# Sample states in 32-partition quarters: row tiles for the updates, column tiles for the numerators

### What is the reference?

```
C_t = f_t C_{t-1} + i_t k_t v_t^T            # each prompt chunk, each sample sequence
h~_t = q_t^T C_t / max(|q_t . n_t|, exp(-m_t))
num  = s @ v + w_inter * (q @ C)             # s: scores within the chunk
kw   = k * w_state
C_new = decay * C + kw^T @ v                 # per head 512 x 512
```

### Which lines change?

The tile E grows from 80 to 128 rows. Sequence s sits at rows 32*(s//4) + 4*(s%4), so that each quarter of 32 partitions has four sequences, and the meta tokens lie in rows 16 to 31. A step c of a head no longer takes one sequence's whole state (512 rows) but the rows `128*((c-1)%4)` onwards of four sequences' states, one of each quarter. An update is then a matmul of 32 rows at row tile 32*r, a numerator one of 32 output columns at column tile 32*r. The masked copy `vm` is made once in four steps; the meta tokens' v gets a masked copy of its own (`vmeta`).

```diff
+def place_of(s, t):
+    return 32 * (s // 4) + 4 * (s % 4) + t
...
-                    e.matmul(out=b[:, :], lhsT=kwE[64:80, dc * 128:(dc + 1) * 128], rhs=vE[64:80, :], start=True, stop=True).then_inc(pe_cu, 1)
+                    e.matmul(out=b[:, :], lhsT=kwE[:, dc * 128:(dc + 1) * 128], rhs=vmeta[:, :], start=True, stop=True).then_inc(pe_cu, 1)
...
-        def sample_update(h, c, dc0):
-            e.wait_ge(act_vm, CH(h, c))
-            for dc in range(dc0, dc0 + 2):
-                b = cu_bank(cus_pos(h, c, dc))
-                e.matmul(out=b[:, :], lhsT=kwE[0:64, dc * 128:(dc + 1) * 128], rhs=vm[c % 2][:, :], start=True, stop=True).then_inc(pe_cu, 1)
+        def sample_update(h, c, r0):
+            e.wait_ge(act_vm, 4 * h + step_i(c) + 1)
+            d0 = 128 * step_dc(c)
+            for r in range(r0, r0 + 2):
+                b = cu_bank(cus_pos(h, c, r))
+                e.matmul(out=b[:, :], lhsT=kwE[32 * r:32 * r + 32, d0:d0 + 128], rhs=vm[step_i(c) % 2][32 * r:32 * r + 32, :], start=True, stop=True,
+                         tile_position=(32 * r, 0)).then_inc(pe_cu, 1)
...
         def sample_num(h, c):
             e.wait_ge(pool_cs, CH(h, c))
-            for dc in range(4):
-                ins = e.matmul(out=SN[0:64, :], lhsT=QM[:, dc, 64 * (c - 1):64 * c], rhs=Csb[c % 2][:, dc, :], start=False, stop=(c == 16 and dc == 3))
+            for r in range(4):
+                ins = e.matmul(out=SN[32 * r:32 * r + 32, :], lhsT=QM[:, step_dc(c), step_i(c), 32 * r:32 * r + 32], rhs=Csb[c % 2][:, r, :], start=False, stop=(c == 16),
+                               tile_position=(0, 32 * r))
             ins.then_inc(pe_snum, 1)
...
-                    ins = e.matmul(out=b[:, 80 * fc:80 * fc + 80], lhsT=w[:, kc, fc * 128:(fc + 1) * 128], rhs=hnT[:, kc, SEQ:SEQ + 80], start=(kc == 0), stop=(kc == 7))
+                    ins = e.matmul(out=b[:, 128 * fc:128 * fc + 128], lhsT=w[:, kc, fc * 128:(fc + 1) * 128], rhs=hnT[:, kc, SEQ:SEQ + 128], start=(kc == 0), stop=(kc == 7))
...
             mlstm_E(h)
-            e.wait_ge(act_pj, pj_read(("v", h, 0)))
+            e.wait_ge(act_vmeta, h + 1)
             chunk_update(h, 0, 0)
...
# ScalarE, head_tile_E, after z and the transposes of the head before
-            mask_v(h, 1)
+            e.wait_ge(act_pj, pj_read(("v", h, 0)))
+            if h > 0:
+                e.wait_ge(pe_cu, cu_pos(h - 1, 0, 3) + 1)
+            e.activation(out=vmeta[:, :], in_=vE[:, :], func=AF.Copy, scale=cfs("ET")[:, 16:17]).then_inc(act_vmeta, 1)
+            mask_v(h, 0)
...
# ScalarE, head_chunk
-            if c < 16:
-                mask_v(h, c + 1)
+            if c % 4 == 2 and c < 14:
+                mask_v(h, c // 4 + 1)
...
# VectorE, head_tile_E: QM filled by four operations instead of one
-            e.tensor_tensor(out=QM[:, :, :].rearrange("p c (s x) -> p c s x", x=68)[:, :, :, 0:4],
...
+            for i in range(4):
+                ins = e.tensor_tensor(out=QM[:, :, i, :].rearrange("p c (r x) -> p c r x", x=32)[:, :, :, 4 * i:4 * i + 4],
...
+        def state_rows(state, h, c):
+            d0 = 128 * step_dc(c)
+            return state.ap().rearrange("(r i) h d v -> i h d r v", i=4)[step_i(c), h, d0:d0 + 128]
```

More of the change, by code:

```diff
@@ L18 @@
 SEQ = 128 * NCH
-NTOK = SEQ + 80
+NTOK = SEQ + 128
 EPS = 1e-6
@@ L33, in _pool_mats @@
         prev = np.zeros((128, 128), np.float32)
-        meta = np.zeros((80, 128), np.float32)
+        meta = np.zeros((128, 128), np.float32)
         for t in range(128):
@@ L40, in _pool_mats @@
                     prev[128 + j, t] += 1.0 / w
-                    meta[80 + j, t] += 1.0 / w
+                    meta[32 + j, t] += 1.0 / w
             cur[t, t] -= 1.0
-        c = np.zeros((64, 64), np.float32)
+        c = np.zeros((128, 64), np.float32)
         h0 = np.zeros((120, 64), np.float32)
@@ L85, in _struct_consts @@
     t = np.arange(128)
-    s = np.arange(64)
     pf.add("maskP", (t[:, None] <= t[None, :]).astype(np.float32))
-    pf.add("maskS", ((s[:, None] // 4 == s[None, :] // 4) & (s[:, None] <= s[None, :])).astype(np.float32))
+    sample = t % 32 < 16
+    pf.add("maskS", ((t[:, None] // 4 == t[None, :] // 4) & (t[:, None] <= t[None, :]) & sample[:, None]).astype(np.float32))
     sel = np.zeros((36, 8), np.float32)
@@ L95, in _struct_consts @@
     pf.add("I4", np.eye(4))
-    et = (s[:, None] // 4 == np.arange(16)[None, :]).astype(np.float32)
+    et = np.zeros((128, 17), np.float32)
+    for s in range(16):
+        et[place_of(s, 0):place_of(s, 4), s] = 1.0
+    et[16:32, 16] = 1.0
     pf.add("ET", et)
+    pf.add("EI", (sample[:, None] & (t[:, None] % 32 // 4 == np.arange(4)[None, :])).astype(np.float32))
     for name, a in _pool_mats().items():
@@ L104, in _struct_consts @@
     rm[:, 0:SEQ:128] = 0.0
-    rm[:, SEQ:SEQ + 64:4] = 0.0
-    rm[:, SEQ + 64] = 0.0
+    rm[:, SEQ:SEQ + 128:4] = 0.0
+    for r in range(1, 4):
+        rm[:, SEQ + 32 * r + 16:SEQ + 32 * r + 32] = 0.0
+    rm[:, SEQ + 17:SEQ + 32] = 1.0
     return pf, pb, rm
@@ L135, in build @@
     xs = din("xs", [64, D])
+    xe = din("xe", [128, D])
     spool = din("spool", [240, D])
@@ L139, in build @@
     smT = din("smT", [4, 16])
-    meta = din("meta", [16, D])
     w_in = din("w_in", [D, NIN])
@@ L244, in build @@
     yln = [keep("yln%d" % i, [128, 512], BF16) for i in range(2)]
-    ylnE = keep("ylnE", [64, 512], BF16)
+    ylnE = keep("ylnE", [128, 512], BF16)
     SWT = keep("SWT", [128, 128], BF16)
     yTb = [keep("yTb%d" % i, [128, 4, 512], BF16) for i in range(2)]
[L248 to L254, removed]
+    kwE = keep("kwE", [128, 512], BF16)
+    vE = keep("vE", [128, 512], BF16)
+    kTE = keep("kTE", [128, 4, 128], BF16)
+    GE = keep("GE", [128, 512])
+    SWTE = keep("SWTE", [128, 128], BF16)
+    vm = [keep("vm%d" % i, [128, 512], BF16) for i in range(2)]
+    vmeta = keep("vmeta", [128, 512], BF16)
+    QM = keep("QM", [128, 4, 4, 128], BF16)
     yTE = keep("yTE", [128, 4, 64], BF16)
-    place[0] = max(place[0], free0 + 47744)
+    assert place[0] <= free0 + 46912, place[0] - free0
+    place[0] = free0 + 46912
     offs_cst = place[0]
@@ L301, in cols, with step_i, step_dc, quarters @@
     def cols(t):
-        return (SEQ, SEQ + 80) if t == 0 else (128 * (t - 1), 128 * t)
-    def nt(t):
-        return 80 if t == 0 else 128
+        return (SEQ, SEQ + 128) if t == 0 else (128 * (t - 1), 128 * t)
+    def step_i(c):
+        return (c - 1) // 4
+    def step_dc(c):
+        return (c - 1) % 4
+    def quarters(ap):
+        return ap.rearrange("p (r x) -> p r x", x=32)[:, :, 0:16]
+    def sixteens(ap):
+        return ap.rearrange("p (r x) -> p r x", x=16)
     blocks = []
@@ L476, in build @@
         sem("pe_" + n) for n in ("tp", "pj", "wcol", "decb", "S", "nd", "num", "snum", "cu"))
-    act_sq, act_tp, act_pj, act_lf, act_dec, act_w, act_thr, act_GR, act_GRE, act_af, act_sqy, act_vm, act_cb, act_ef = (
-        sem("act_" + n) for n in ("sq", "tp", "pj", "lf", "dec", "w", "thr", "GR", "GRE", "af", "sqy", "vm", "cb", "ef"))
+    act_sq, act_tp, act_pj, act_lf, act_dec, act_w, act_thr, act_GR, act_GRE, act_af, act_sqy, act_vm, act_vmeta, act_cb, act_ef = (
+        sem("act_" + n) for n in ("sq", "tp", "pj", "lf", "dec", "w", "thr", "GR", "GRE", "af", "sqy", "vm", "vmeta", "cb", "ef"))
     dve_nfb, dve_xn, dve_dec, dve_w, dve_thr, dve_DM, dve_decb, dve_wcol, dve_nbS, dve_mnew, dve_mask, dve_cu, dve_nb, dve_den, dve_var, dve_varE, dve_yln, dve_ylnE = (
@@ L513, in tokens, with normed, shaped, features @@
             for kc in range(8):
-                ins = e.matmul(out=b[0:nt(t), :], lhsT=hnT[:, kc, c0:c1], rhs=w[:, kc, :], start=(kc == 0), stop=(kc == 7))
+                ins = e.matmul(out=b[:, :], lhsT=hnT[:, kc, c0:c1], rhs=w[:, kc, :], start=(kc == 0), stop=(kc == 7))
             ins.then_inc(pe_pj, 1)
-        def features(what, j, g, dc, n=512):
+        def normed(kc, g):
+            return quarters(hnT[:, kc, SEQ:SEQ + 128]) if g == 4 else hnT[:, kc, 512 * g:512 * g + 512]
+        def shaped(b, g):
+            return sixteens(b[:, 0:64]) if g == 4 else b[:, :]
+        def features(what, j, g, dc):
             b = bank((what, j, g, dc))
@@ L521, in features @@
             for kc in range(8):
-                ins = e.matmul(out=b[:, 0:n], lhsT=w[:, kc, dc * 128:(dc + 1) * 128], rhs=hnT[:, kc, 512 * g:512 * g + n], start=(kc == 0), stop=(kc == 7))
+                ins = e.matmul(out=shaped(b, g), lhsT=w[:, kc, dc * 128:(dc + 1) * 128], rhs=normed(kc, g), start=(kc == 0), stop=(kc == 7))
             ins.then_inc(pe_pj, 1)
@@ L533, in gates @@
             b = bank(("gate", g))
-            n = 80 if g == 4 else 512
+            n = 128 if g == 4 else 512
             for kc in range(8):
@@ L551, in columns @@
                 c0, c1 = cols(t)
-                ins = e.matmul(out=ST[0:nt(t), 256 + 8 * t:264 + 8 * t], lhsT=G3[0:36, c0:c1], rhs=cfs("sel"), start=True, stop=True)
```

(86 more changed lines are left out.)

120 lines of the change are left out of this document (57 added, 63 removed).

### Where does the old version spend its time?

How to read it: one execution, slowest core, us unless ns; L and a number is a source line. 1 busy time by engine, 2 the same in 40 slices (tenths; PEclk the granted TensorE clock), 3 DMA queues, 4 the chain that set the end, 5 groups by cost and what they waited for, 6 DMA issues and landing times.

```text
span 1616.0 us, 28013 instructions; the slowest of 8 cores (1604.3 to 1616.0 us)
## 1 busy us (share of the span) xinstructions
PE 1478.7 (92%) x8257; PEld 689.4 (43%) x8408; DVE 820.6 (51%) x1459; ACT 701.4 (43%) x1327; POOL 413.2 (26%) x390
## 2 busy tenths in 40 slices
PE   4788698999999999999999999999985999699995
PEld 2444354444444444444444444444432444344443
DVE  1433423756675766675676575676670222124434
ACT  3544323565564556564565655565551111112112
POOL 3111001433343433343333343343340000000001
PEclk9899889999999999999999999999997999999998
DMA  9785024646579755589665499566589221954524
GB/s 172 151 171 96 16 82 89 175 148 167 157 190 203 209 144 151 150 207 209 187 169 144 144 209 223 159 170 170 133 197 223 79 78 56 195 138 166 172 60 148
DMA packets 140252, 246.68 MB, mean 153 GB/s; under 512 B 14427, under 2 KB 53211, under 8 KB 140090
## 3 DMA queue, kind: packets, MB, share of 16 engines
q1 hardware_dynamic: 100014, 205.47, 43.3%
q0 software_dynamic: 40096, 39.41, 17.7%
HBM read 190.87 MB, written 94.11 MB: 176 GB/s over the span
## 4 chain that ended last, share of the span: by engine, by line
PE 82%; DMA 7%; issue 4%; DVE 4%; ACT 1%; POOL 1%; SPq 1%; DVEq 0%; ACTq 0%; POOLq 0%
PE PJ L514 29%; PE PJ L522 8%; PE CU L572 4%; PE CU L566 4%; PE SN L648 3%; PE NUM L627 3%; PE CU L787 3%; PE SN L787 2%; PE CU L522 2%; DMA ring<-wbm 2%; PE PJ L787 2%; PE NUM L522 2%; PE CU L728 1%; DMA ring<-w_in 1%; PE CU L514 1%
## 5 line engine op out<-in xcount | busy, mean ns | idle before, releaser
L514 PE MATMUL PJ<-ring,hnT 128*128 128x512 bf16 (+1 forms) x2196 | 522.7, 379 | 8.2 <-issue 7.6
L514 PEld LDWEIGHTS PJ<-ring,hnT 128*128 128x128 bf16 (+1 forms) x2256 | 207.7, 99 | 277.6 <-issue 55.5
L1155 DVE SCALAR_TENSOR_TENSOR Cst<-Cst,decb,CU 128x512 f32<-128x512 f32 x256 | 179.4, 742 | 73.3 <-PE CU L566 71.8
L1165 DVE SCALAR_TENSOR_TENSOR Css<-Css,decb,CU 128x512 f32<-128x512 f32 x256 | 179.9, 744 | 59.2 <-PE CU L572 59.1
L1399 POOL TENSOR_SCALAR to<-to 128x512 f32<-128x512 f32 x64 | 95.8, 1496 | 404.6 <-ACT to L870 404.6
L929 ACT ACTIVATE Cbf<-Cst,decb 128x512 bf16<-128x512 f32 x256 | 176.3, 713 | 15.8 <-DVE Cst L1153 15.8
L522 PE MATMUL PJ<-hnT,ring 128*128 128x512 bf16 (+1 forms) x716 | 159.7, 373 | 11.5 <-ACT qT L870 8.8
L967 ACT ACTIVATE GR<-zs,sm 128x512 f32<-128x512 f32 x64 | 46.2, 722 | 184.8 <-POOL sm L1404 184.8
L1381 POOL CAST Csb<-Css 128x2048 bf16<-128x2048 f32 x64 | 121.0, 1891 | 0.0
L522 PEld LDWEIGHTS PJ<-hnT,ring 128*128 128x128 bf16 x736 | 69.9, 100 | 94.9 <-issue 17.4
L1402 POOL TENSOR_TENSOR zs<-to,zs 128x512 f32<-128x512 f32 x64 | 81.0, 1265 | 82.2 <-ACT zs L870 82.2
(11 more groups left out here) (271 smaller groups left out, 1958.6 us busy)
## 6 DMA issues: line engine op xcount, KB each, us to landing
Css<-sC SPq DMA_DIRECT2D x64, 1024.0 KB, 8.8
C_s<-Css SPq DMA_DIRECT2D x64, 1024.0 KB, 6.6
ring<-w_in POOLq DMA_DIRECT2D x28, 1024.0 KB, 16.3
yTs<-ysp SPq DMA_DIRECT2D x32, 512.0 KB, 5.7
xt<-xp SPq DMA_DIRECT2D x16, 512.0 KB, 8.1
ysp<-yTb SPq DMA_DIRECT2D x16, 512.0 KB, 4.8
ypS<-ypsp SPq DMA_DIRECT2D x32, 256.0 KB, 5.3
xr<-xp SPq DMA_DIRECT2D x16, 512.0 KB, 5.3
```

What stands on the lines that cost most here:

```text
L514: ins = e.matmul(out=b[0:nt(t), :], lhsT=hnT[:, kc, c0:c1], rhs=w[:, kc, :], start=(kc == 0), stop=(kc == 7))
L1155: e.scalar_tensor_tensor(out=cst[:, dc, :], in0=cst[:, dc, :], scalar=decb[:, 4 * c + h:4 * c + h + 1], in1=CU[n % 2][:, :], op0=ALU.mult, ...
L1165: e.scalar_tensor_tensor(out=cst[:, dc, :], in0=cst[:, dc, :], scalar=decb[:, dcol:dcol + 1], in1=CU[n % 2][:, :], op0=ALU.mult, op1=ALU.a ...
```

### How long did it take before?

| | |
|---|---|
| time, median of 3 runs | 1615.35 us (1614.4 to 1618.83) |
| profiled execution: time, span of its slowest core | 1617.52 us, 1616.0 us |
| TensorE busy | 1478.7 us (92%), 8257 matmuls |
| VectorE busy | 820.6 us (51%) |
| ScalarE busy | 701.4 us (43%) |
| GpSimd busy | 413.2 us (26%) |
| chain that ended last | PE 82%, DMA 7%, issue 4%, DVE 4% |
| granted TensorE clock, mean of the core | 0.971 |

### Faster or slower?

Change in run time: -0.42%.

The kernel after takes 1612.0 us against 1616.82 us in the same comparison, a ratio of 0.9958 with a 95% interval of 0.9941 to 0.9976: some 7 us faster by the ratio, where 30 were forecast. Some executions of every kernel run with the cores of one die at a lower granted clock and take longer; the times given are medians that include them, while the ratios, and a range of executions where one is given, leave them out.

The account below looks back on a forecast made before the run. Inside a head TensorE was taken to bound the kernel. Updates 24, numerators 11 and 2, less 5 at the heads, gave 32 us off 1615, less a little for imperfect overlap: 1585 us, range 1566 to 1608.

Parts of the forecast that it names:

- state traffic "keeps its size": Loads and stores of the states: their size stays the same; the sum has no term for them.
- The rest of the sum: Gains of 24 us at updates, 11 and 2 at numerators, less 5 at the heads: 32 us off 1615.
- an allowance of 2: Taken off the 32 us gain as "a little for imperfect overlap", giving 1585 us.
- Updates: Sample updates, two pairs in each of 64 chunks: row tiles sharing the array save about 0.2 us a pair, 22 to 27 us.
- Numerators: Four per chunk as column tiles, 0.98 to perhaps 0.3 us; kept only before q projections, 11 us, some 2 us elsewhere.
- VectorE's chain: At the prompt's second update: frees two banks independently of sample numerators, so TensorE comes 0.7 us sooner and waits 0.7 longer.
- Costs at the heads: Where a head begins: masked v for meta tokens, three small VectorE operations, wider q tile; 1 to 1.5 us per head, 5 us.
- The strongest way to the other side: Tiled matmuls, eight per chunk: unhidden weight loads and drains cost about 0.1 us each, 1635 us; chance of over 0.3% slower 0.11.

### Why was the prediction wrong?

**Failed: state traffic "keeps its size", and so costs nothing.** The prediction took equal bytes for equal cost and had no term for transfers. The changed kernel fetches and stores each 1 MB step as four pieces of 256 KB from four sequences' states, 16 MB apart, in place of one piece. Where a head begins, five weight blocks of 1 MB pass together with the states and the DMA engines are full. There the z weights came late, TensorE waited for weights 18.5 us in all on the slowest core, its granted clock fell (0.59 in the worst 5 us) and the next matmuls ran slow. This is the main cause of the small gain: with only the addresses put back to one piece the same kernel took 1583.4 us instead of 1612.0 (ratios to the kernel before of 0.9816 and 0.9958, 23 us apart), and with only the addresses changed the old kernel became 1.2% slower, some 19 us. On a core with long waits the steps inside the heads were no longer than with one piece; its three boundaries between heads took 41.0, 41.4 and 34.2 us against 31.1 each. Which cores are hit changes from run to run, and the time is that of the slowest.

How the pattern makes the weights late stays open. The rate of bytes at full engines was lower with four pieces by 8% in one stretch (207 against 226 GB/s) and by 3% in a stretch 8 us later, and in the old kernel by 1% (218 against 220) though the waits came there too. Pieces 4 MB apart cost time as well (1601.3 us, where kernels with one piece took 1580.8 and 1586.3 on the same chip); loads and stores were not tried apart. Issuing three weight loads later didn't cure it (1606.4 us).

**The rest of the sum: right in total, in part by luck.** The forecast was 1585 us without such a loss, 32 us less an allowance of 2, and the kernel with one-piece transfers took 1583.4, which is 30 us under the kernel before on its chip. But the parts differ. Inside the heads 37 us were forecast and 27 came; for the heads' beginnings a cost of 5 us was forecast and a gain of 5 came. The two errors cancel.

- Updates, "a pair costs one stream less, about 0.2 us": a pair went from 0.54 to 0.32 us, as forecast. What the prediction didn't see is that row tiles aren't needed for it. With full 128-row matmuls in place of the row tiles the kernel took 1580.8 us, no more. Before, each 64-row pair paid about 0.1 us on entering and about 0.1 us on leaving the smaller shape; full-array matmuls save those 0.2 us, the row tiles save one stream of 0.2 us and still pay them.
- Numerators, "0.7 us less, but only the chunk before a q projection keeps it": they fell by 0.65 us (0.98 to 0.33), and TensorE's waits for VectorE's freed banks rose from 3.9 to 30.0 us in all. Short steps took 12.06 us both with column tiles and with full-width numerators; steps with the q projection 18.07 and 18.37 us. VectorE's chain was read rightly. Against full-width numerators the column tiles are worth about 4 us by the steps.
- By steps, from the first store to the last on cores without waits for weights: 47 short ones 15 us less (12.37 to 12.06 us for most), 12 with q 11 us (19.02 to 18.07), three boundaries 5 us (32.6 to 33.1 became 31.1).
- Costs at the heads, "5 us": the wait for the masked v came (6.8 us), but the wait for the q evacuations fell from 8.8 to 2.0 us, so the boundary got cheaper instead of dearer. This term had the wrong sign.
- The strongest way to the other side, 0.1 us more for each tiled matmul and 1635 us, didn't come: four tiled numerators took 0.33 us and a pair 0.32. Its sum was also wrong, since 64 x 0.4 and 5 us on top of 1615 are 1646.

The Trainium skill, "TensorEngine Tiling (Array Packing)", Key Properties, says that a change of the tiling mode drains TensorE. The traces fit, with about 0.1 us at each of the two changes, though they don't show a drain as such. The Trainium skill, "TensorE: Matmul & The Clock Gate", Part 3, gives 2.38 times for three column tiles. No run here has three; four took 0.33 us against 0.86 for four full-array matmuls, 2.6 times, and about 2 times when the 0.1 us of entering the shape is counted (0.43 against 0.86).

### What carries over to other kernels?

A regrouping of work that leaves the bytes alone can still change how the transfers lie in memory; look for the stretches in which the DMA engines are full and ask what waits there. Before packing small matmuls into tiles, time the same work as full-array matmuls with zero rows: where only two were neighbours, as here, the change of shape cost what the tiling saved. Here that points to a kernel that wasn't run: the old grouping, one sequence and one piece per step, with its sample tile padded to 128 rows and columns. It would avoid both the four pieces and the changes of shape, at the price of a masked copy of v in each step as before. Look at the spans of all cores, since a stall that hits some of them takes the gain of all. And when a total comes out right, compare its parts too.

### What did the runs show of the hardware that was not expected?

- Where the DMA engines were full, 1 MB transfers in rows of 2 KB, as four pieces 16 MB apart, made other loads late enough for TensorE to wait up to 22.9 us in all on a core, against 2.9 us at most with one piece (the old kernel with only the addresses changed). The rates differed by only 1 to 8%, and in a steady stretch the DMA share was nearly the same (0.58 and 0.56).
- Full-array matmuls with other rows or columns filled were faster than half-size ones among full-size neighbours: four numerators 0.86 us against 0.98 with 64 columns, a pair of updates with its change of shape 0.66 us against 0.86 with 64 rows.
- A wait of 8.3 us of TensorE cost another 1.4 us in the eight matmuls behind it, since they ran at a lower granted clock (3.27 against 1.89 us).
